# A two-layer hybrid decoder on eight cores: new order at both ends, tanh for sigmoid, and another rule for dealing out the projections

## What was changed

**Opening.** SP issues the five small constants right after x tile 0, and the lora weights (`wl`, with a semaphore of their own) after x tile 3; the other small weights wait until the first cast has landed. POOL's first three casts wait until the second x tile is squared and its power taken. In window -1 the norm stages of the four tiles are spread over more slots, `lora` and `pa` of pairs 0 and 1 stand earlier, `pc` of pair 0 later, and group X1 of unit 0 moves to window 0 (due in slot 25). The five groups that window -1 uses (`FIRST_ONLY`) aren't stored there; unit 1 casts them a second time and stores them then (`KEPT`).

**End.** Window 8 runs chunk 0 of O0 to O7, then chunk 1 of O5, O6, O7 (still in the buffers) and of O0 to O4, which are loaded again under the names P0 to P4. Tiles 0 and 1 have their post-norm beside the second half. The four residual tiles are loaded in slots 36 to 39 of window 7 (tiles 2 and 3 into a free `hT`). POOL issues the last four stores.

**Tanh.** sigmoid(z) = (1 + tanh(z/2))/2: ACT runs Tanh at scale 0.5, the scan adds the 1 (its first operation is an add now), two tensor_tensor instructions per pair become scalar_tensor_tensor, and constants are halved ahead.

**Dealing.** A slot's `long` is the longer of DVE's and ACT's estimated stages. The room of a slot is up to the level as before, or up to `long` where that is longer, but at most 1.3 levels.

```diff
-            e.activation(out=tw[:, :], in_=bank("LW", u, p)[:, :], func=AF.Sigmoid, bias=pc(u, W0 + p)).then_inc(*a_pr.hit(u, p, "sgw"))
+            e.activation(out=tw[:, :], in_=bank("LW", u, p)[:, :], func=AF.Tanh, scale=0.5, bias=pc(u, W0 + p)).then_inc(*a_pr.hit(u, p, "sgw"))
...
-                ins = e.tensor_tensor_scan(out=tcs[:, s_], data0=ones[:, :], data1=tw[:, s_], initial=0.0, op0=ALU.mult, op1=ALU.add)
+                ins = e.tensor_tensor_scan(out=tcs[:, s_], data0=ones[:, :], data1=tw[:, s_], initial=0.0, op0=ALU.add, op1=ALU.add)
...
-            e.tensor_tensor(out=tw[:, :], in0=te[:, :], in1=tw[:, :], op=ALU.subtract).then_inc(*v_pr.hit(u, p, "pw"))
+            e.scalar_tensor_tensor(out=tw[:, :], in0=te[:, :], scalar=-1.0, in1=tw[:, :], op0=ALU.add, op1=ALU.subtract).then_inc(*v_pr.hit(u, p, "pw"))
...
     for p, u, t in ((2, w, 2), (3, w, 11), (0, w + 1, 48), (1, w + 1, 56)):
-        put(t + 2 * (p == 0), u, "lora", p)
-        for i, at in enumerate((3, 4)):
+        put(t + (1 if w < 0 and p == 0 else 2 * (p == 0)), u, "lora", p)
+        for i, at in enumerate((3, 4) if w >= 0 else (0, 0) if p else (1, 1)):
             put(t + at, u, "pa", p, i)
...
-        put(t + 8, u, "pc", p)
-    put(49, w + 1, "lo")
+        put(t + 8 + 2 * (w < 0 and p == 0), u, "pc", p)
+    put(49 if w >= 0 else 48, w + 1, "lo")
...
+    if w == NU:
+        post = ((None, 14, 15, 16), (None, 16, 17, 18), (None, 27, 28, 29), (None, 28, 29, 30))
...
+        if w == NU - 1:
+            put(36 + i, w, "ldo", i)
...
-    d += [(w - 1, "O%d" % i, 2, 6, 39 if light else 25) for i in range(8)]
+    if w < NU:
+        d += [(w - 1, "O%d" % i, 2, 6, 39 if light else 25) for i in range(8)]
+    else:
+        d += [(w - 1, "O%d" % i, (0,), 6, 12) for i in range(8)]
+        d += [(w - 1, g, (1,), 13, 25) for g in ("O5", "O6", "O7", "P0", "P1", "P2", "P3", "P4")]
+    d += [(w, "X1", 2, 0, 25)] * first(w)
...
+    long = [max(sum(W.get(st[0], 0) for st in s[t] + small[t]) for W in (WORK_V, WORK_A)) for t in range(NT)]
     total = sum(x[2] for x in todo)
-    level = 0
-    while sum(max(0, level - x) for x in used) < total:
+    level, room = 0, [0] * NT
+    while level < 20000 and sum(room) < total:
         level += 64
+        room = [max(0, level - used[t], min(level * 1.3, long[t]) - used[t]) for t in range(NT)]
...
-        if FIRST[l, g] != j:
+        if not FIRST[l, weights(g)] <= j <= KEPT[l, weights(g)]:
             return
...
-        for j in range(NW):
-            pool_cast(q, j)
         e.memset(nhalf[:], -0.5)
...
+                if st == ("n1", 0, 1):
+                    for j in range(NW):
+                        pool_cast(q, j)
...
+    def sp_first(q):
         e = q.e
         for i in range(4):
             e.dma_start(out=xin(0, i), in_=rows(x_d, 0, i)).then_inc(*(d_x if i < 2 else d_xs)[i % 2].hit(0, i, "n"))
             if i == 0:
+                for tl, src in ((pcol, pcol_d[:, :]), (sk, sink_d[0:1, :].partition_broadcast(128)), (flag, flag_d[:, :]), (idx, idx_d[:, :]), (distF, distF_d[:, :])):
+                    e.dma_start(out=tl[:], in_=src).then_inc(*d_cst.hit())
+                d_cst.mark("all")
                 e.dma_start(out=pw[:], in_=prew_d[0:1, :].partition_broadcast(128)).then_inc(*d_pw.hit(0, "pre"))
                 e.dma_start(out=cb[:], in_=cb_d[:, :]).then_inc(*d_cb.hit("cb"))
...
-                if c == FIRSTC[u, g] and FIRST[l, g] == j:
+                if j == 0 and c == FIRSTC[u, g]:
+                    sp_stage(q)
+                if c == FIRSTC[u, g] and KEPT[l, weights(g)] == j:
```

More of the change, by code:

```diff
@@ L46, in beside_light, with first @@
     return u >= 0 and u + 1 < NU and not full(u + 1)
+def first(u):
+    return u == 0
 def before(u, par=False, layer=False):
@@ L87, with weights @@
 GNAMES = list(GCOLS)
+for _i in range(5):
+    GCOLS["P%d" % _i] = GCOLS["O%d" % _i]
+def weights(g):
+    return "O" + g[1] if g[0] == "P" else g
 FULL_ONLY = ("gn1", "gn2", "yt", "ldo", "o1", "o2", "o3", "S", "T", "V", "OT", "kp", "bd", "pm", "dn", "sg", "zp")
@@ L225, in deal @@
     for u, g, cnt, lo, hi in dense(w):
-        for c in range(cnt):
+        for c in range(cnt) if isinstance(cnt, int) else cnt:
             n = parts(u, g, c)
@@ L236, in deal @@
     for t in range(NT):
-        aim += max(0, level - used[t])
+        aim += room[t]
         due = 0
@@ L247, in deal @@
             todo.remove(x)
-            last = x[3:5]
+            last = x[3:5 + (w == NU)]
             got += x[2]
@@ L272 @@
 J = {ug: j for j, ug in enumerate(JL)}
+FIRST_ONLY = ("X0", "A0a", "A0b", "A1a", "A1b")
 FIRST = {}
 for _j, (_u, _g) in enumerate(JL):
-    FIRST.setdefault((lay(_u), _g), _j)
+    FIRST.setdefault((lay(_u), weights(_g)), _j)
+KEPT = dict(FIRST)
+for _g in FIRST_ONLY:
+    KEPT[0, _g] = J[1, _g]
 FIRSTC, LASTC, LASTIN = {}, {}, {}
@@ L280 @@
         LASTC[st[1], st[2]] = st[3]
-        if st[2][0] != "O":
+        if st[2][0] not in "OP":
             LASTIN[st[1]] = st[1:]
@@ L331 @@
 NPC = 49
-OMU, OKA, NKK, MUF = 0, 13, 17, 21
-NDC = 34
+OMU, OKA, NKK, MUF, HKK = 0, 13, 17, 21, 34
+NDC = 38
 def make_consts():
@@ L599, in build @@
     d_gx = [sig("dma_gather%d" % i, 16) for i in range(2)]
+    d_end = sig("dma_last_out", 16)
+    d_gl = [sig("dma_last_x%d" % i, 16) for i in range(2)]
     d_o = [sig("dma_out%d" % i, 16) for i in range(2)]
@@ L1459, in dve_prog @@
                 dve_prep(q, kind, *a)
+                q.wait_ge(d_wl, "all")
+                e.tensor_copy(out=wl[:], in_=stg[0][:]).then_inc(*v_set.hit("wl"))
+            elif st == ("akrk", 0, 0):
+                dve_lane(q, kind, *a)
                 dve_stage(q)
@@ L1583, in sp_load @@
         l = lay(u)
-        if FIRST[l, g] == j:
+        f = KEPT[l, weights(g)]
+        if j <= f:
             return
@@ L1637, in sp_prog, with store_tile @@
         d_stg.mark("all")
+    def store_tile(q, u, i):
+        q.wait_ge(v_nm, u, i, "o3")
+        b = UNITS[u][1]
+        q.e.dma_start(out=rows(out_d, b - 2, i) if lay(u) else rows(xs_d[b % 2], b // 2, i), in_=xres(u, i)).then_inc(*(d_end if u == NU - 1 else d_o[i % 2]).hit(u, i))
+    def sp_prog(q):
+        e = q.e
+        sp_first(q)
         for st in STAGES:
@@ L1670, in sp_prog @@
                     e.dma_start(out=dst, in_=src).then_inc(*d_x[i % 2].hit(u, i, kind[2]))
-            elif kind == "o3":
-                u, i = a
-                q.wait_ge(v_nm, u, i, "o3")
-                b = UNITS[u][1]
-                e.dma_start(out=rows(out_d, b - 2, i) if lay(u) else rows(xs_d[b % 2], b // 2, i), in_=xres(u, i)).then_inc(*d_o[i % 2].hit(u, i))
+            elif kind == "o3" and a[0] < NU - 1:
+                store_tile(q, *a)
             elif kind == "z0" and a[1] == 0 and full(a[0]):
```

89 lines of the change are left out of this document (54 added, 35 removed).

## The program it belongs to

```python
def hybrid_layer(x, ...):                       # DEPTH = 2 layers, D_MODEL = 2048, SEQ = 2048
    h = rms_norm(x, pre_w)
    proj = h @ w_in                             # 2048 -> 6016 columns
    za, zb, zc, zd, gate = jnp.split(proj, SPLITS, axis=-1)
    ya = rwkv7_mixer(token_shift(za, mu), ...)  # the "lane": a delta rule, in chunks of 128 tokens
    yb = swa_sink_attention(zb, sinks)
    yc = pool_mixer(zc, pool_w, pool_scale)
    yd = spatial_gating(zd, sgu_norm_w, sgu_w, sgu_b)
    y = jnp.concatenate([ya, yb, yc, yd], axis=-1) * jax.nn.silu(gate)
    return x + rms_norm(y @ w_out, post_w)

# inside rwkv7_mixer
w_log = -jax.nn.softplus(-(w0 + jnp.tanh(wd) @ w_up)) - 0.5
decay = jnp.exp(-jnp.exp(w_log))                # = exp(C0 * sigmoid(w0 + tanh(wd) @ w_up))
a = jax.nn.sigmoid(a0 + ad @ a_up)
k = k * (1.0 + (a - 1.0) * k_a)
```

## Baseline

| | us |
|---|---|
| median of 3 runs | 2697.67 (2683.66 to 2698.79) |
| the profiled execution | 2710.09 |
| span of its slowest core (core 5) | 2708.6 |
| spans of its 8 cores | 2669.9 to 2708.6 |
| PE busy / DVE busy / ACT busy in that span | 2198.2 / 1506.6 / 1221.4 |

### Its profile

How to read it: one execution, slowest core, us unless ns; L and a number is a source line. 1 busy time by engine, 2 the same in 40 slices (tenths; PEclk the granted TensorE clock), 3 DMA queues, 4 the chain that set the end, 5 groups by cost and what they waited for, 6 DMA issues and landing times.

```text
span 2708.6 us, 52093 instructions; the slowest of 8 cores (2669.9 to 2708.6 us)
## 1 busy us (share of the span) xinstructions
PE 2198.2 (81%) x18588; PEld 1399.9 (52%) x18588; DVE 1506.6 (56%) x3648; ACT 1221.4 (45%) x2094; POOL 177.1 (7%) x241
## 2 busy tenths in 40 slices
PE   1797888988879987789778977887788778998885
PEld 1354444755445764347544643475456444676454
DVE  1464565555565565655566566555655565566522
ACT  2343544326643456534444464454443544435622
POOL 1010000000000011000000000000001000010000
PEclk9897889998889999987788988998899789999997
DMA  8799336885223574556532332257349324894144
GB/s 211 148 173 201 111 81 150 196 256 178 71 87 106 172 242 102 133 114 189 165 116 78 140 94 94 94 164 240 113 111 209 112 76 123 180 266 153 63 141 155
DMA packets 60714, 393.12 MB, mean 145 GB/s; under 512 B 7088, under 2 KB 9392, under 8 KB 16048
## 3 DMA queue, kind: packets, MB, share of 16 engines
q1 hardware_dynamic: 48368, 305.91, 33.9%
q0 software_dynamic: 12096, 83.89, 17.9%
HBM read 364.61 MB, written 92.27 MB: 169 GB/s over the span
## 4 chain that ended last, share of the span: by engine, by line
PE 48%; DMA 15%; DVE 14%; ACT 11%; issue 10%; DVEq 1%; SPq 1%; ACTq 0%; POOL 0%; POOLq 0%
PE ps L694 23%; PE ps L687 12%; DMA wsc<-s_wbuf 4%; PE ps L796 2%; PE ps L800 2%; DMA s_wbuf<-w_in_p 2%; DMA s_xt<-x 2%; PE ps L790 2%; DMA s_xt<-xs,s_idx 1%; DVE s_mx L1406 1%; ACT s_Pt L1108 1%; DMA s_yT<-x 1%; DMA s_distF<-role_dist 1%; DMA s_wbuf<-w_out_p 1%; ACT L1029 1%
## 5 line engine op out<-in xcount | busy, mean ns | idle before, releaser
L694 PE MATMUL ps<-s_hT,s_wbuf 128*128 128x512 bf16 x4032 | 1031.1, 402 | 50.6 <-DVE s_carry L1221 11.5
L694 PEld LDWEIGHTS ps<-s_hT,s_wbuf 128*128 128x128 bf16 x4032 | 386.1, 102 | 477.3 <-issue 158.6
L687 PE MATMUL ps<-s_wbuf,s_yT 128*128 128x256 bf16 x3072 | 376.9, 281 | 10.6 <-DVE s_yT L1230 4.6
L1094 ACT CAST s_LTt<-ps 128x512 bf16<-128x512 f32 x384 | 225.0, 586 | 279.5 <-PE ps L796 277.4
L687 PEld LDWEIGHTS ps<-s_wbuf,s_yT 128*128 128x128 bf16 x3072 | 301.6, 101 | 53.8 <-issue 13.4
L1349 DVE TENSOR_TENSOR s_Zt<-ps,s_Zt 128x256 bf16<-128x256 f32 x448 | 187.7, 419 | 146.3 <-PE ps L790 132.4
L1352 DVE CAST s_Lt<-ps 128x512 bf16<-128x512 f32 x320 | 218.7, 683 | 4.3 <-PE ps L800 3.8
L790 PE MATMUL ps<-s_Zt,s_LTt 128*128 128x64 bf16 x1536 | 114.7, 200 | 115.1 <-DVE s_Zt L1349 56.7
L687 PE MATMUL ps<-s_wbuf,s_hT 128*128 128x256 bf16 x1536 | 188.5, 279 | 0.3 <-DVE s_ot L1422 0.3
L790 PEld LDWEIGHTS ps<-s_Zt,s_LTt 128*128 128x128 bf16 x1536 | 82.7, 101 | 178.0 <-issue 158.6
L687 PEld LDWEIGHTS ps<-s_wbuf,s_hT 128*128 128x128 bf16 x1536 | 149.7, 100 | 22.7 <-issue 2.4
(11 more groups left out here) (226 smaller groups left out, 3407.9 us busy)
## 6 DMA issues: line engine op xcount, KB each, us to landing
s_wbuf<-wsc SPq DMA_DIRECT2D x133, 1024.0 KB, 5.8
wsc<-s_wbuf SPq DMA_DIRECT2D x60, 1024.0 KB, 10.1
s_wbuf<-w_in_p POOLq DMA_DIRECT2D x44, 1024.0 KB, 11.1
s_xt<-x SPq DMA_DIRECT2D x22, 1024.0 KB, 8.5
s_wbuf<-w_out_p POOLq DMA_DIRECT2D x16, 1024.0 KB, 12.6
s_wbuf<-wsc SPq DMA_DIRECT2D x24, 512.0 KB, 4.7
s_pw<-pre_norm_w SPq DMA_DIRECT2D x8, 1024.0 KB, 10.8
xs<-s_xt SPq DMA_DIRECT2D x8, 1024.0 KB, 7.2
```

The source lines that it names most:

```text
L687: mm = e.matmul(P[:, ii * 256:(ii + 1) * 256], lhsT=src[:, k, i * 128:(i + 1) * 128], rhs=wt[:, k, :], start=(k == 0), stop=(k == 15))
L694: mm = e.matmul(P[:, :], lhsT=wt[:, k, c * 128:(c + 1) * 128], rhs=h[:, k, :], start=(k == 0), stop=(k == 15))
L1094: e.copy(out=LTt[k % 2][:, :, :].rearrange("p h t -> p (h t)"), in_=S1[:, :]).then_inc(*a_ln.hit(G, "LT", k))
```

## A guess before measuring

Taken as bounds: an opening wait, then PE and DMA together, holes in windows 0, 4 and 6, and a serial tail. Terms -30 - 13 - 12 - 14 = -69 from 2697.7 gave 2628 us, range 2580 to 2662.

## Measured

The edit saved 2.7% of the run time.

The changed kernel took 2617.64 us (median of 4 runs, 2615.98 to 2624.21), beside 2694.36 us for the kernel before (4 runs): a ratio of 0.9725, 95% interval 0.969 to 0.9761. That is about 77 us less where 69 were worked out. The sum came near by luck, as its terms did not: one was 2.5 times too small, one was worth nothing, and one had its size in part from the wrong argument.

What follows compares the result with a forecast made beforehand.

Steps and rivals of the forecast that it cites:

- Opening: Start of the kernel up to U1's landing: reordered loads, held casts and five stores left out were to save 30 us.
- the DMA's: Opening costed by DMA work: without five stores (12 us) and 14 us of idle time, U1 lands at 197 us, 30 earlier.
- the least that the opening can give: Low bound of the opening's gain: 12 us, the DMA time of the five stores left out.
- the hole of unit 0: Window 0, slots 33 to 38: 26 us with PE busy for 12.3; its 13.7 idle us were to absorb moved quarters.
- the lane's side: Opening costed by compute: dense work at 40 us, not 66.3; lane at 81 us, 47 earlier, 40 net of X1.
- End: Last projection and tail: tail 18.9 us in place of 33.8, reload adding 2, so -13 us, from -15 to -3.
- Tanh: ACT's table loads: 51 of 59 go, 19 lie on the chain that ended last, 11.8 us in sum, so -12 us.
- My upper bound, 40: High end of the tanh gain in us, if the waits of PE and DVE behind ACT shrink as well.
- Dealing: Windows 0, 4 and 6: quarters move to later slots, early slots get shorter, three times 4.7 us, so -14 us.
- my own low end, 0: Low end of the dealing's gain in us, if the lane held the early slots.
- Second casts: Unit 1's five casts replacing loads, in window 0's second half: costed at nothing given 16 us of slack; otherwise 25 us.
- the slower rival: Second casts hold POOL at their buffers' stores and gn1 behind them stops DVE and the lane: 2771 us; chance 0.04.

## Looking back

### Why the prediction came near

**Opening: -30 worked out, some -32 measured by the stretches, in part for the wrong reason.** Of the two sides I took the DMA's, later by my sum, and 12 of its 30 us were the stores that are left out. Those are worth nothing, though I had called them the least that the opening can give: I held the engines' idle time at 18 us, and it isn't fixed. Up to 197 us, where U1 lands with the stores and without, they worked for 0.88 of the time in the changed kernel and for 0.95 with the stores back. U1 did land at 197 us, as said, and the load of the next x behind it ends the hole of unit 0. The chain to that load goes over PE until 147 us, and then over a cast, its store and U1's cast. So neither side sets the opening alone, and no run tells them apart.

By the lane's side dense work started at 37.2 us (mean; 40 worked out), `z0` came at 90.1 and not 81, and X1's 7 us came back in unit 0 as costed: 38 - 7 = 31, where I had 47 - 7; whether these 7 are X1's matmuls or its cast and store isn't shown. The 9 us that I missed lie behind the first dense matmul. On core 1, 35.2 us go from there to the copy of A1a's second chunk (38.32 to 73.53) where I had 25.5, the pace of the last projection without a pause: PE waited 1.6, 1.7 and 2.5 us for other engines on the way, and X0 took 9.87 us and not 7 (last section); that is 8.7 of the 9.7. From the copy to the lane it was 17.6 us in place of 15, and dense work had started 1.7 early.

**End: -13 worked out, some -8 measured by the stretches** (the tail 11.4 us shorter than before, the last unit 3.2 longer). The tail is 23.0 us and not 18.9, because the last store moved to POOL: I had costed "a POOL issue and the last wait" at 1.3, and its drain took 4.2 behind the landing. With SP it is 18.2. The reload hardly stretched the projection: it took 57.1 us (2535.2 to 2592.3) beside 56.05, and PE waited for a load twice, 0.41 and 0.32 us, so the loads overlap. By the 358 GB/s or so that the Trainium skill (DMA: Bandwidth & Descriptors, Bandwidth) gives each of two cores that stream, the pass would add nothing, an estimate; it added 1.1 us. The last unit's stretch is longer by 2 to 5 us in all kernels with the new end; one of these is the projection, and where the others lie is open.

**Tanh: -12 worked out, -30 to -37 measured.** The mechanism was right, the term was mis-sized. The chain that ended last names one path of many. It passed 19 of the loads, but 42 of the 59 start behind a wait of ACT. The earlier trace rows said so: 37.5 us of idle time in front of 24 loads, ended by DVE. Each of these stood in some pair's chain; that the next pair waits for it is argued, not shown. 54 loads went, where I had 51. On top of that comes PE's clock, which I hadn't costed. My upper bound, 40, held for the sizes measured, though the interval with the Sigmoid back reaches 47. By the drain that the Trainium skill (ScalarE: Activation LUTs, What ACT_TABLE_LOAD costs) adds to each load the term would have been 25, nearer to what came. But no row shows a drain here either: in the row above the Exp starts 0.01 us behind the load, and 61 loads cost 37 us, 0.6 each, which is less than a load alone takes.

**Dealing: -14 worked out, 0 measured.** Two steps failed. The early slots did not get shorter: with 40 matmuls fewer, unit 4's first three eighths took 85.4 us in place of 85.8, which is the condition of my own low end, 0. And PE's later arrival is not taken in by the hole: the quarters move from one busy stretch to the next, as unit 4 shows. In units 0 and 6 the hole's end hangs on the load of the next x, and there ACT's wait for it grew (9.4 to 12.9 us in unit 0, 4.5 to 8.4 in unit 6, old rule to new, means of eight cores), while in unit 4 it went from 5.0 us to nothing. In unit 0 only one quarter went from an eighth to the next. No run issues that load earlier, so what it would give is open. Unit 1, which I had not named, gained 10 us, 5 each in its third and fifth eighths; which quarters' order does it isn't settled.

**Second casts: 0 and 0.** POOL's waits for stores went from 171.0 us to the row below (us, times, longest), so the slower rival had nothing to stand on.

```profile
POOL s_wbuf L1558 <- DMA wsc<-s_wbuf: 146.5, 13, 25.8
```

With the sizes measured the sum is -32 - 8 - 30 + 0 = -70, or -77 with the 37 of the loads: tanh's 18 us and more made up for the dealing's 14 and the end's 5, which is luck.

### What to carry to other kernels

Count the instructions that a removal takes off behind a wait, not those that the last chain happens to pass: if the idle time stands ahead of the instruction and ends with a release, no idle time hides it. Transfers put where the DMA engines had idle time cost nothing here (five stores, at a share of 0.66), and one put where they had next to none came late (30.8 us for a tile of x); ask for each who waits for it, and undo that one. Before filling a hole, look up what ends it. Moving work towards a hole pays only for what lands in the hole, and what a program does last should not be a store on a queue whose engine still has to drain.

### What was not expected of the hardware

POOL's drain behind a store that it issued last ended 4.2 us after the landing; SP's, behind its own, within 0.3 us.

X0's first matmuls of 512 columns follow each other at 0.43 us and later ones at 0.21 to 0.22, though the granted clock of that stretch reads 1.00. The trace explains it: its first record of the granted clock begins at 44.03 us on core 1, at 1.00, and the first matmul at the faster pace starts at 44.14; on the other seven cores the two agree within 0.1 us as well. A stretch ahead of the first record reads 1.00, though nothing is recorded there. This is the weight load's row for three of the first ones on core 1:

```profile
39.13 0.15 PEld L727 LDWEIGHTS ps<-s_hT,s_wbuf 128*128 128x128 bf16 x1 [0.28 <-issue]
39.55 0.15 PEld L727 LDWEIGHTS ps<-s_hT,s_wbuf 128*128 128x128 bf16 x1 [0.28 <-issue]
39.98 0.15 PEld L727 LDWEIGHTS ps<-s_hT,s_wbuf 128*128 128x128 bf16 x1 [0.27 <-issue]
```

0.43 is the pace of 1.2 GHz if 0.215 is that of 2.4. Thirteen of them cost 2.8 us. In the 11.8 us ahead PE had worked for 5.6, on the last three tiles' transposes, with waits of 2.0, 2.8 and 1.4 us between; in the kernel before, on core 5, it had worked for 7.5 of the 10.0 us ahead, the first record, at 1.00, begins 1.6 us before X0, and X0's matmuls came at 0.22 from the first one on, as on all its cores but one.

POOL's power of one column took 2.66 us beside DVE's add of two SBUF tiles, and 0.55 without it; both rows are of the tail of the changed kernel:

```profile
2595.46 0.55 POOL L1582 TENSOR_TENSOR s_nsm<-s_nsm,s_nhalf 128x1 f32<-128x1 f32 x1 [12.25 <-DVE s_nsm L1467]
2598.64 2.29 DVE L1484 TENSOR_TENSOR s_hT<-s_hT,s_o 128x2048 f32<-128x2048 f32 x1
2598.67 2.66 POOL L1582 TENSOR_TENSOR s_nsm<-s_nsm,s_nhalf 128x1 f32<-128x1 f32 x1 [2.66 <-DVE s_nsm L1467]
```
